# Where a norm sums its squares: in the phase that makes x, or in the phase that uses it

## What was changed

The sum of the squares is made where x is made, and kept in a tile (sq_sum) that outlives the phase. In the setup phase ScalarE squares each token tile once it is copied, and VectorE halves it three times. In the output phase ScalarE squares each feature tile after the down projection has been added to it, and VectorE adds it to the sum: three additions among the work of the second group, four between and after the last bank additions. The input and final phases begin with TensorE's product of ones and that sum. In the input phase the loads come in another order (the norm weights first, the stored convolution rows after the second weight slab), the first weight group is loaded outside the loop, and the first slab alone is split ahead of the scaled tiles. The final phase loads the table for both functions once.

```diff
 
         self.top, tokp_end = work + FT * TOK, self.top
         self.down_slab = self.take(SLOTS, 512)
+        self.sq_sum, self.sq_spare = (self.view(self.top + i * TOK, TOK) for i in range(2))
         self.silu = self.take(4, HALF)
         self.rstd2 = self.take(TOK)
         assert self.top <= tokp_end
...
 
         @block.gpsimd
         def _(pool):
-            pool.memset(m.tokp[:, NT - 1], 0.0)
+            pool.memset(m.tokp[:, NT - 1], 0.0).then_inc(sig["last_tile_cleared"], 1)
 
         @block.tensor
         def _(pe):
...
             dve.tensor_tensor(sm, pr[:, 0:2], pr[:, 2:4], ALU.add).then_inc(sig["bounds"], 1)
             dve.wait_ge(sig["bounds"], 7)
             dve.tensor_tensor(m.lb[:, 2:4], sm, pr[:, 0:2], ALU.subtract)
+            dve.wait_ge(sig["last_tile_cleared"], 1)
+            for i in range(NT):
+                n = tile_rows(i)
+                x = sq[i % 2]
+                dve.wait_ge(sig["squares"], i + 1)
+                for step, left in enumerate((4, 2, 1)):
+                    if step > 0:
+                        dve.wait_ge(sig["halved"], 2 * i + step)
+                    out = m.sq_sum[:, i * P:i * P + n].unsqueeze(1) if left == 1 else x[:, 0:left, 0:n]
+                    dve.tensor_tensor(out, x[:, 0:left, 0:n], x[:, left:2 * left, 0:n], ALU.add
+                                      ).then_inc(sig["halved" if left > 1 else "summed"], 1)
 
         @block.scalar
         def _(act):
...
                     act.copy(m.x[:, 4 * g:4 * g + 4, i * P:i * P + n],
                              m.bank[1 + u % 6][:, 0:4 * n].rearrange("p (k t) -> p k t", k=4)
                              ).then_inc(sig["x_taken"], 1)
+                act.wait_ge(sig["x_taken"], 2 * i + 2)
+                if i > 1:
+                    act.wait_ge(sig["summed"], i - 1)
+                act.activation(sq[i % 2][:, :, 0:n], m.x[:, :, i * P:i * P + n], ACT.Square).then_inc(sig["squares"], 1)
...
 
 def norm_total(pe, m, sig, total):
 
-    pe.wait_ge(sig["square_sum"], KT - 1)
     for half in range(2):
         pe.matmul(m.bank[half][:, 0:HALF], m.c("ones"), total[:, HALF_OF[half]], start=True, stop=True
                   ).then_inc(sig["total"], 1)
...
 
         @block.sync
         def _(sp):
-            sp.dma_start(wrows[0:48, :], d["gd_conv_w"][one].rearrange("o j (t p) -> (o j t) p", p=P)
-                         ).then_inc(sig["rows_loaded"], 16)
             for at, name in ((48, "norm1_w"), (56, "norm2_w")):
                 sp.dma_start(wrows[at:at + KT, :], d[name][one].rearrange("o (k p) -> (o k) p", p=P)
                              ).then_inc(sig["rows_loaded"], 16)
-            sp.dma_start(bufs[0:OLD, :], d["state_gdn_conv"][one].rearrange("o b j n -> (o b j) n")
-                         ).then_inc(sig["stored_rows_loaded"], 16)
+            sp.dma_start(wrows[0:48, :], d["gd_conv_w"][one].rearrange("o j (t p) -> (o j t) p", p=P)
+                         ).then_inc(sig["rows_loaded"], 16)
             w = d["w_in"]
-            with sp.Fori(0, 3) as j:
+            for k in range(KT):
+                slabs.load(sp, k, 0, rows_of(w, one, k, slice(GD_QKV, GD_QKV + 512)))
+                if k == 1:
+                    sp.dma_start(bufs[0:OLD, :], d["state_gdn_conv"][one].rearrange("o b j n -> (o b j) n")
+                                 ).then_inc(sig["stored_rows_loaded"], 16)
+            with sp.Fori(1, 3) as j:
                 for k in range(KT):
                     slabs.load(sp, k, j, rows_of(w, one, k, bass.ds(j * 512 + GD_QKV, 512)))
             for key, name, n in (("ibias", "ml_i_bias", 4), ("fbias", "ml_f_bias", 4), ("negA", "gd_A_log", 4),
...
         @block.tensor
         def _(pe):
             slabs.all_free(pe)
+            norm_total(pe, m, sig, m.sq_sum)
             pe.wait_ge(sig["rows_loaded"], 48)
             pe.transpose(m.bank[7][:, 0:64], wrows[0:64, :], m.c("ident", 64)[:, 0:64]).then_inc(sig["rows_turned"], 1)
             pe.wait_ge(sig["stored_rows_loaded"], 16)
...
 
             act.sem_inc(sig["first_banks_read"], 4)
             nc.scalar.preload_act_table_set(EXP_LN)
-            for k in range(KT):
-                norm_square(act, m, sig, k, sq[k])
+            norm_rstd(act, m, sig, rstd)
             slabs.high(act, 0, 0)
-            slabs.high(act, 1, 0)
-            norm_rstd(act, m, sig, rstd)
             for k in range(KT):
                 h.high(act, k)
-                if k + 2 < KT:
-                    slabs.high(act, k + 2, 0)
+                if k + 1 < KT:
+                    slabs.high(act, k + 1, 0)
             deltanet, others = stream(act, high, act.copy, 0, convolve, norm, activations)
             deltanet()
             act.wait_ge(sig["last_taken"], 2)
...
             slabs.all_split(dve)
             dve.wait_ge(sig["rows_turned"], 1)
             dve.tensor_copy(m.colw, m.bank[7][:, 0:64]).then_inc(sig["colw_ready"], 1)
-            for k in range(2, KT + 1):
-                norm_sum(dve, m, sig, k, sq)
-            dve.wait_ge(sig["stored_rows_turned"], 1)
-            dve.tensor_copy(m.gdS[:, :, :, 0:CONV - 1],
-                            m.bank[6][:, 0:GT * OLD].rearrange("p (t b j) -> p t b j", t=GT, b=NSEQ)
-                            ).then_inc(sig["rows_placed"], 1)
-            dve.wait_ge(sig["rows_placed"], 1)
-            dve.sem_inc(sig["last_banks_read"], 4)
-            slabs.low(dve, 0, 0)
-            slabs.low(dve, 1, 0)
+
+            def place_rows():
+
+                dve.wait_ge(sig["stored_rows_turned"], 1)
+                dve.tensor_copy(m.gdS[:, :, :, 0:CONV - 1],
+                                m.bank[6][:, 0:GT * OLD].rearrange("p (t b j) -> p t b j", t=GT, b=NSEQ)
+                                ).then_inc(sig["rows_placed"], 1)
+                dve.wait_ge(sig["rows_placed"], 1)
+                dve.sem_inc(sig["last_banks_read"], 4)
+
+            def behind(k):
+
+                if k == 0:
+                    slabs.low(dve, 0, 0)
+                    place_rows()
+                if k + 1 < KT:
+                    slabs.low(dve, k + 1, 0)
+
             dve.wait_ge(sig["colw_ready"], 1)
-            norm_apply(dve, m, sig, h, m.colw[:, 48:56], rstd, lambda k: slabs.low(dve, k + 2, 0) if k + 2 < KT else None)
+            norm_apply(dve, m, sig, h, m.colw[:, 48:56], rstd, behind)
             deltanet, others = stream(dve, low, copy, 1, convolve, norm, lambda n, i: None)
             deltanet()
...
                         elif b == 7:
                             mm.then_inc(slabs.used(s), 1)
 
-        def down(split, tile, evac):
+        def down(split, tile, evac, more):
 
             for e in range(2 * FT):
                 if e + 6 < 2 * FT:
...
                     evac(DOWN0 + e // FT)
                 if e + 2 < 2 * FT:
                     tile(e + 2)
+                more(e)
+
+        def square_place(k):
+
+            return (m.sq_sum, m.sq_spare, rstd)[2 - k % 2 if k else 0]
 
         @block.scalar
         def _(act):
...
             tile(0)
             gates(DOWN0 - 1)
             tile(1)
-            down(high_down, tile, lambda g: None)
+
+            def square(k):
+                g, t = DOWN0 + k // 4, k % 4
+                act.wait_ge(sig["first_banks_read" if t < 2 else "last_banks_read"], 4 * g + 4 + 2 * (t % 2) + 2)
+                if k > 2:
+                    act.wait_ge(sig["down_sum"], k - 2)
+                act.activation(square_place(k), m.x[:, k], ACT.Square).then_inc(sig["down_squares"], 1)
+
+            down(high_down, tile, lambda g: None, lambda e: square(e - FT - 3) if 0 <= e - FT - 3 < 4 else None)
+            for k in range(4, KT):
+                square(k)
 
         @block.vector
         def _(dve):
...
             scaled(DOWN0 - 1)
             product(DOWN0 - 1)
             tile(1)
-            down(low_down, tile, lambda g: add(g, g - DOWN0))
+
+            def square_sum(k):
+                dve.wait_ge(sig["down_squares"], k + 1)
+                if k > 1:
+                    dve.wait_ge(sig["down_sum"], k - 1)
+                dve.tensor_tensor(m.sq_sum, m.sq_sum, square_place(k), ALU.add).then_inc(sig["down_sum"], 1)
+
+            def add_last(g):
+
+                for t in range(4):
+                    for b in (2 * t, 2 * t + 1):
+                        dve.wait_ge(sig["bank_done"], 8 * g + b + 1)
+                        x = m.x[:, 4 + t, HALF_OF[b % 2]]
+                        dve.tensor_tensor(x, x, m.bank[b][:, 0:HALF], ALU.add
+                                          ).then_inc(sig["first_banks_read" if b < 4 else "last_banks_read"], 1)
+                    if t > 0:
+                        square_sum(3 + t)
+                square_sum(7)
+
+            down(low_down, tile, lambda g: add(g, 0) if g == DOWN0 else add_last(g),
+                 lambda e: square_sum(e - FT - 5) if 1 <= e - FT - 5 < 4 else None)
 
 
 def final_phase(nc, m, d):
...
     m.top = m.arena
```

(12 more changed lines are left out.)

## What the kernel has to compute

```python
def _rmsnorm(x, w):
    xf = x.astype(jnp.float32)
    return xf * lax.rsqrt(jnp.mean(xf * xf, axis=-1, keepdims=True) + EPS) * w.astype(jnp.float32)
...
    h = _rmsnorm(x, norm1_w).astype(dt)
    proj = jnp.einsum('btd,de->bte', h, w_in).astype(f32)
    ...                                    # three recurrences on parts of proj, joined to mix
    x = x + jnp.einsum('bte,ed->btd', mix, w_out)
    h2 = _rmsnorm(x, norm2_w).astype(dt)
    gate, up = jnp.split(jnp.einsum('btd,df->btf', h2, w_gate_up), 2, axis=-1)
    x = x + jnp.einsum('btf,fd->btd', jax.nn.silu(gate) * up, w_down)
...
    y = _rmsnorm(x, final_norm_w).astype(x.dtype)
```

## The kernel as it stood

| what | value |
|---|---|
| median of three runs | 1896.31 us (1895.27 to 1897.54) |
| the profiled execution, its own time | 1899.84 us |
| its span in the profile | 1898.0 us |
| TensorE busy, share of the span | 1734.0 us, 91% |
| VectorE, ScalarE busy | 971.5 us (51%), 833.1 us (44%) |
| granted TensorE clock, mean | 0.959 |
| granted clock, 945 to 963 us and 1870 to 1898 us | 0.50 and 0.63 |
| seven additions of squares, last norm (L381) | 4.65 us |
| the norm's total on TensorE, four matmuls (L388) | 2.18 us |

### One profiled run, no edit

How to read it: one execution, slowest core, us unless ns; L and a number is a source line. 1 busy time by engine, 2 the same in 40 slices (tenths; PEclk the granted TensorE clock), 3 DMA queues, 4 the chain that set the end, 5 groups by cost and what they waited for, 6 DMA issues and landing times. The chain is left out here.

```text
span 1898.0 us, 35775 instructions
## 1 busy us (share of the span) xinstructions
PE 1734.0 (91%) x13446; PEld 1663.4 (88%) x13446; DVE 971.5 (51%) x2136; ACT 833.1 (44%) x1860; POOL 99.6 (5%) x171
## 2 busy tenths in 40 slices
PE   5999978887899999999889999789689999999995
PEld 4999968776799999999889998688569999999995
DVE  5265356766654333445363833676675433334444
ACT  5234644666353333333242355466563433333332
POOL 0020110003000000000001010100210000000000
PEclk8999999997999999999989999999789999999997
DMA  4321100004475233322043210000336633223201
GB/s 165 100 84 41 45 5 1 1 1 76 148 107 114 87 88 88 105 82 69 3 140 94 81 50 1 4 1 1 64 86 127 123 88 88 88 88 100 84 28 48
DMA packets 128707, 132.81 MB, mean 70 GB/s; under 512 B 32630, under 2 KB 95522, under 8 KB 128584
## 3 DMA queue, kind: packets, MB, share of 16 engines
q1 hardware_dynamic: 128584, 131.22, 26.0%
HBM read 121.53 MB, written 9.66 MB: 69 GB/s over the span
## 5 line engine op out<-in xcount | busy, mean ns | idle before, releaser
L308 PE MATMUL bank<-arena 128*128 128x272 f32 (+4 forms) x3488 | 1013.5, 291 | 26.6 <-DVE arena L352 13.3
L310 PE MATMUL bank<-arena 128*128 128x272 f32 (+4 forms) x3488 | 1010.7, 290 | 0.0
L309 PE MATMUL bank<-arena 128*128 128x272 f32 (+4 forms) x3488 | 1006.2, 288 | 0.0
L308 PEld LDWEIGHTS bank<-arena 128*128 128x128 f32 (+1 forms) x3488 | 654.6, 188 | 33.3 <-issue 16.5
L309 PEld LDWEIGHTS bank<-arena 128*128 128x128 f32 (+1 forms) x3488 | 655.9, 188 | 3.0 <-issue 2.1
L310 PEld LDWEIGHTS bank<-arena 128*128 128x128 f32 (+1 forms) x3488 | 655.6, 188 | 0.9
L352 DVE TENSOR_TENSOR arena<-sbuf,arena 128x512 fp32r<-128x512 f32 x296 | 200.8, 688 | 296.2 <-ACT arena L348 294.5
L348 ACT CAST arena<-sbuf 128x512 fp32r<-128x512 f32 x296 | 180.1, 618 | 327.5 <-PE bank L310 317.0
L3017 DVE TENSOR_TENSOR arena<-sbuf,arena 128x544 fp32r<-128x544 f32 x88 | 63.7, 724 | 141.8 <-ACT arena L2951 141.8
L352 DVE TENSOR_TENSOR arena<-arena 128x512 fp32r<-128x512 f32 (+1 forms) x128 | 87.2, 701 | 82.7 <-ACT arena L348 82.2
L2951 ACT CAST arena<-sbuf 128x544 fp32r<-128x544 f32 x88 | 56.9, 647 | 163.3 <-PE bank L310 158.5
(11 more groups left out here) (384 smaller groups left out, 1806.1 us busy)
## 6 DMA issues: line engine op xcount, KB each, us to landing
sbuf<-in_w_gate_up SPq DMA_DIRECT2D x176, 256.0 KB, 3.1
arena<-in_w_in SPq DMA_DIRECT2D x96, 256.0 KB, 2.8
sbuf<-in_w_down SPq DMA_DIRECT2D x88, 256.0 KB, 2.7
arena<-in_w_in SPq DMA_DIRECT2D x32, 260.0 KB, 2.7
sbuf<-in_w_out SPq DMA_DIRECT2D x32, 256.0 KB, 4.3
sbuf<-in_state_gdn_S SPq DMA_DIRECT2D x8, 512.0 KB, 5.9
out_s_S<-sbuf SPq DMA_DIRECT2D x8, 512.0 KB
arena<-in_x_prompt SPq DMA_DIRECT2D x4, 512.0 KB, 7.4
```

The costliest lines, as they stand in the source:

```text
L308: pe.matmul(out, wH, hH, start=first, stop=False)
L309: pe.matmul(out, wH, hL, start=False, stop=False)
L310: return pe.matmul(out, wL, hH, start=False, stop=last)
```

## Timing with the edit

Change in run time: -0.41%.

The changed kernel took 1887.14 us (median of 12 runs, 1884.64 to 1892.03), the kernel before 1896.22 us beside it. The ratio is 0.9959, with a 95% interval of 0.9952 to 0.9967: faster by 6 to 9 us, forecast 8.4. Runs of one kernel differ by several microseconds with the clock that TensorE was granted: those of the changed kernel lie between 1884.6 and 1887.8 us at a mean clock of 0.963 to 0.965, and between 1890.3 and 1892.0 us at 0.960 to 0.963. The profiled execution of before took 1899.84 us (clock 0.959), that of after 1884.64 us (0.964). Their 15 us are more than the change made, so each edge, the end of one phase and the start of the next, is read by itself. A phase is taken to start with ScalarE's first instruction in it.

A forecast was written before the change was run, and what follows sets the result against it. TensorE was taken to bound the kernel almost everywhere but idle at the three edges. Gains 7.7 + 2 x 5.7 = 19.1 us, costs 5.1 + 2 x 2.8 = 10.7: 8.4 us less, 1888 us (1884 to 1893, 8 in 10).

The forecast's parts named there:

- one serial chain: At the three edges touched TensorE stands idle and a serial chain sets the time, so what is moved counts in full.
- The single large term: Final phase: scaling starts 3.5 us after the phase begins instead of 11.2 us, 7.7 us earlier.
- The cap on the input phase: Input phase: first slab arrives near 5.7 us, limiting the first product's gain to 5.7 us in each of two layers.
- The setup term: Setup: five squares go between ScalarE's unbroken copies, so with VectorE's halvings setup ends 5.1 us later.
- The tail behind the last bank additions: End of each output phase: four more VectorE additions at 0.66 us each lengthen it by about 2.8 us, twice.
- the squares and additions inside the second down group: Output phase, second down group: this added work is hidden, since both engines are half idle there.

## Afterwards

### Why the prediction was right, and where a step was off

**The main cause is that three serial norm chains, behind which TensorE stood idle, were taken off the starts of phases: that gains 19.2 us, and the places to which the squares and additions went give 10.3 us back.** The forecast was 1888 us, the time 1887.14 us, against 1896.22 us before. By the profiles of before and after the starts gain 6.1 and 5.5 us up to the first product of the two input phases (13.68 to 7.58 us and 14.38 to 8.84 us after the phase begins) and 7.6 us up to the scaling of the last norm (11.21 to 3.58 us). The places where the sum is now made cost 5.7 us in setup, 1.9 and 2.7 us behind the last bank additions of the output phases. That leaves 8.9 us less; the ratio of the runs says 6 to 9. That the median comes within 1 us of the forecast is in part luck, as the changed kernel's runs fall into two groups, 1884.6 to 1887.8 and 1890.3 to 1892.0 us.

**Each edge, the end of one phase and the start of the next, was costed as one serial chain, and runs bear that out.** With the changed output and final phases but setup and input phases as before, the kernel took 1893.62 us (0.2 to 3.6 us less than before): the last norm pays for both tails with a little over. With the squares left out of setup the first product came 4.7 us sooner and the median fell to 1883.71 us. With the squares of the last four tiles left out of the output phase the stretch from its last bank additions to the next phase fell from 7.01 to 4.32 us after layer 2, the value of before, and the time to 1879.87 us.

**The single large term was the final phase, and it was right.** The forecast let the scaling start 3.5 us after the phase; it started at 3.58. Eight squares and their additions are gone (the additions alone took 4.65 us), and with them two table loads of 1.28 us, one ahead of each function of the root; the second stood between the two functions and so on the chain. The table is now loaded once, beside TensorE's total (2.17 us), and costs no time of its own. So 6.35 us of the gain lie ahead of the total and 1.28 us behind it. The Trainium skill, "ScalarE: Activation LUTs", section "Table sets: the hidden batching unit", says that ln followed by exp needs one load, since one set holds both, and its section "What ACT_TABLE_LOAD costs" puts the instruction at 1283 ns; the traces agree, with one load instead of two and 1.28 us each.

**The cap on the input phase was right in size and wrong in name.** The prediction let the first weight slab hold the first product, at about 8.6 us (its own terms, 5.7 us and four steps of 0.6 to 0.7, add up to 8.1 to 8.5). It starts at 7.58 and 8.84 us, but in layer 2 the slab was ready 0.7 us earlier: TensorE waited 3.02 us for the stored convolution rows, whose load now stands behind two slabs of 256 KB, and went from their transposes into the product. The new order of the loads therefore earned little. With the loads of the input phase back in the order of before, the first product came at 8.52 and 8.86 us, held by the slab, and the kernel took 1887.46 us. So of the 11.6 us the order accounts for 0.9, in layer 1, and taking the norm's chain off the start for the rest.

**The setup term was sized well, but it is not one number.** Forecast 5.1 us, 5.7 between the two profiles. A square of 1,024 columns took 1.06 us, where 1.05 had been worked out from squares of 544 columns. The Trainium skill, "ScalarE: Activation LUTs", section "What ACT_TABLE_LOAD costs", gives an activation with immediate operands 186 ns and 0.833 ns for each column, 1.04 us here as an estimate; the trace agrees. Setup with the squares lasted 11.84 to 11.86 us from the first copy to the next phase in three profiles; without them it lasted 6.02 to 7.26 us in three others, since ScalarE's copies then wait for TensorE's transposes of x, which took 5.63 to 7.07 us though nothing held them up. The squares hide that, so they cost 4.6 to 5.8 us.

**The tail behind the last bank additions was sized well, though the two profiles show less after layer 1.** VectorE's work there grew by 2.7 us in both layers, as forecast (2.8). From its last addition to the next phase the turn of the loop after layer 1 takes a time that varies: 4.99 us in the profile of before, 4.17 us in that of after. So these two profiles show 1.9 us there, where the longer work alone gives 2.7. The profile of after is the odd one: three other kernels with the added squares took 10.45 to 10.69 us from the first of the last bank additions to the next phase, against 9.93 in it, and two without took 7.98 and 8.06.

**The rest of the distance between the two profiles is not the change.** They differ by 15.1 us in span; 6.2 of it lie outside the edges, and 3.8 of these between the first product and the last bank additions of layer 1 (905.57 us before, 901.79 after). There the granted clock was 0.94 from 120 to 150 us and from 360 to 420 us before, and 1.00 after. With setup and input phases as before, and only the output and final phases changed, the stretch took 902.25 us without these dips; with the changed input phase, and the squares left out of setup, it took 905.36 us with both. So the dips, and these 3.8 us, are no consequence of where the squares are summed. It also shows that the squares and additions inside the second down group, which the prediction put at nothing, are hidden: with the same dips the stretch took 905.36 us with them and 905.57 without. The other 2.4 us, in layer 2 and the end of the final phase, were not taken apart.

### What to carry to other kernels

A norm's sum of squares belongs where its input is made, if that place has idle time beside the engine that bounds; only the last pieces, whose input is made last, then cost anything, here 2.7 us against 5.5 to 7.6 us at the start of the next phase. Before believing a gain at a phase's start, look for the wait that ends second: behind the norm stood a slab and a small load within a microsecond of each other, and reordering them mostly swapped which one held the first product. Work that lengthens the one chain that ends a phase, as the squares do in setup, is hardly hidden at all.

### What the runs showed of the hardware that was not expected

The four matmuls of the norm's total ran at either level of TensorE's clock, by what stood before them. Views of stretches (columns: stretch, its length, busy time and instructions of PE, PEld, DVE, ACT and POOL, granted clock, DMA share, GB/s), the first of the kernel with setup's squares left out, the second of the changed kernel, each from TensorE's last transpose of x to the total and through it:

```profile
18.05:20.70 2.65, 0.00 (x1) 0.03 (x1) 0.00 (x0) 1.71 (x4) 0.14 (x1) 1.00 0.00 1
20.70:21.86 1.16, 1.15 (x4) 0.65 (x4) 0.00 (x0) 0.48 (x2) 0.00 (x0) 1.00 0.09 26
```

```profile
17.60:25.86 8.26, 0.01 (x1) 0.04 (x1) 4.66 (x12) 5.75 (x10) 0.13 (x1) 0.76 0.00 0
25.86:28.01 2.15, 2.15 (x5) 1.22 (x5) 0.00 (x0) 0.47 (x2) 0.00 (x0) 0.50 0.33 98
```

After 2.65 us of idling the granted clock was still 1.00 (2.4 GHz) and the total took 1.16 us; after 8.27 us, which the squares in setup cause, it was 0.50 (1.2 GHz) and the total took 2.15 us. So the moved work also costs TensorE its full clock at the next phase's start; in the input phase the stored rows came later than either total, and nothing was lost by it. In the final phase it counts: with the squares of the last four tiles left out of the output phase TensorE idled 1.91 us before the total instead of 4.59, the total took 1.58 us instead of 2.17, and scaling started 3.04 us after the phase instead of 3.58.

The turn of the loop over the layers takes 4.2 to 5.0 us from VectorE's last addition to the next phase, where the same end of the output phase reaches the final phase, with no jump back, in 1.25 us (1.68 in one profile of six). The Trainium skill, "Runtime: NRT & Kernel Launch", section "Instruction fetch mechanics", says that a taken branch to a page outside the fetched window stalls for a fetch. The rows of this case show the longer gap at the jump; that a fetch fills it no run here shows.
